# The second weight of each expert as one transfer of 4 MB instead of two of 2 MB

**Profile.** One profiled execution on the slowest core, in us unless ns is written; L12 is line 12 of the kernel. 1 busy time (PEld: TensorE's weight loads), 2 busy tenths in 40 slices (PEclk: granted clock), 3 DMA queues, 4 the chain that ended last, 5 costly groups with the idle time before them and its releaser, 6 DMA issues.

```text
span 1585.8 us, 31267 instructions
## 1 busy us (share of the span) xinstructions
PE 1536.8 (97%) x13039; PEld 806.9 (51%) x13040; DVE 511.7 (32%) x941; ACT 247.1 (16%) x509; POOL 311.4 (20%) x449
## 2 busy tenths in 40 slices
PE   7999999999999999999999999999999999999993
PEld 4655555665445533355556656655565344433331
DVE  4104555242435442233224222422242223222322
ACT  4213434233422100001000100010001000100001
POOL 2000002341100202122212221221222122221111
PEclk9999999999999999999999999999999999999996
DMA  8121130521261699999999999999999999999985
GB/s 237 27 67 41 40 80 27 170 79 30 66 263 53 252 393 400 410 415 414 409 411 415 415 408 412 415 414 408 411 415 416 406 413 416 414 409 409 417 338 176
DMA packets 108446, 468.17 MB, mean 295 GB/s; under 512 B 29591, under 2 KB 71615, under 8 KB 83794
## 3 DMA queue, kind: packets, MB, share of 16 engines
q1 hardware_dynamic: 94610, 446.55, 70.0%
q0 software_dynamic: 13792, 21.00, 6.0%
HBM read 452.41 MB, written 19.29 MB: 297 GB/s over the span
## 4 chain that ended last, share of the span: by engine, by line
PE 80%; DMA 15%; DVE 2%; issue 1%; ACT 1%; DVEq 0%; PEld 0%; SPq 0%; POOL 0%; ACTq 0%; PEldq 0%; POOLq 0%
PE ps L1625 34%; DMA ring<-in_expert_w 14%; PE ps L1220 12%; PE ps L1643 11%; PE ps L1367 7%; PE ps L1647 5%; PE ps L1557 4%; PE ps L1352 2%; PE ps L1329 2%; PE ps L1339 1%; ACT mixT L1023 1%; PE ps L1507 0%; PE ps L1619 0%; PE ps L1531 0%; PE ps L1229 0%
## 5 line engine op out<-in xcount | busy, mean ns | idle before, releaser
L1625 PE MATMUL ps<-ring,oT_fox 128*32 128x512 f32 x6144 | 673.3, 594 | 3.1 <-DMA ring<-in_expert_w 3.1
L1625 PEld LDWEIGHTS ps<-ring,oT_fox 128*32 128x32 f32 x6144 | 314.1, 110 | 339.5 <-issue 164.2
L1643 PE MATMUL ps<-ring,hT 128*32 128x512 f32 x2048 | 298.7, 596 | 3.2 <-DMA ring<-in_expert_w 3.2
L2183 DVE TENSOR_TENSOR mixT<-ps,mask 128x768 f32<-128x768 f32 x64 | 61.0, 952 | 679.4 <-PE ps L1625 679.4
L1647 PE MATMUL ps<-ring,hT 128*32 128x256 f32 x2048 | 190.3, 381 | 0.0
L1647 PEld LDWEIGHTS ps<-ring,hT 128*32 128x32 f32 x2048 | 105.9, 110 | 115.1 <-issue 64.1
L1367 PE MATMUL ps<-hT,ring 128*128 128x512 f32 x304 | 137.0, 597 | 0.0
L1147 ACT ACTIVATE mixT<-mixT 128x768 f32<-128x768 f32 x32 | 27.0, 845 | 616.8 <-DVE mixT L2187 578.6
L1643 PEld LDWEIGHTS ps<-ring,hT 128*32 128x32 f32 x2048 | 90.9, 110 | 37.7 <-DMA ring<-in_expert_w 3.6
L843 POOL DMA_INDIRECT oT_nsa<-table,pc x93 | 99.9, 1074 | 47.4 <-POOL pc L838 28.0
L1220 PE MATMUL ps<-hT,ring 128*128 128x512 f32 x208 | 90.4, 594 | 0.2 <-ACT hT L953 0.2
(11 more groups left out here) (303 smaller groups left out, 1150.2 us busy)
## 6 DMA issues: line engine op xcount, KB each, us to landing
ring<-in_expert_w SPq DMA_DIRECT2D x192, 2048.0 KB
ring<-in_w_in SPq DMA_DIRECT2D x28, 512.0 KB, 4.7
ring<-in_w_out SPq DMA_DIRECT2D x8, 512.0 KB, 8.5
ring<-in_w_in SPq DMA_DIRECT2D x1, 2144.0 KB, 12.5
xs<-in_x SPq DMA_DIRECT2D x4, 512.0 KB, 5.1
ring<-in_w_in SPq DMA_DIRECT2D x8, 256.0 KB, 3.6
ring<-in_w_proj_nsa SPq DMA_DIRECT2D x16, 128.0 KB, 3.0
ring<-in_w_proj_fox SPq DMA_DIRECT2D x8, 256.0 KB, 3.2
```

The lines of the kernel that those rows point to most:

```text
L1625: ins = pe.matmul(wide(ps[TG * j:TG * j + TG, g, :]), xT[b][:, g, c, :], up_slab(c, j), start=(c == 0), stop=(c == NK - 1), tile_position= ...
L1643: pe.matmul(ps[TG * q:TG * q + TG, 4, :], gT[b][:, q // 2, c, :], ring[:, NK + j, at:at + 512], start=False, stop=(c == NK - 1), tile_posi ...
L2183: return dve.tensor_tensor(to, half, b_up[:, 256 * n:256 * n + 256].unsqueeze(1).broadcast_to([P, NG, 256]), ALU.add)
```

**Starting point.**

| what | value |
|---|---|
| time, median of 3 runs | 1587.13 us (1586.44 to 1589.32) |
| the profiled execution's own time | 1587.47 us, span 1585.8 us |
| PE busy | 1536.8 us, 97% of the span |
| first product, L1625 | 6144 matmuls, 673.3 us, 594 ns each |
| second product, L1643 and L1647 | 2048 of 596 ns and 2048 of 381 ns, 298.7 and 190.3 us |
| expert weights | 192 transfers of 2048 KB |
| chain that ended last | PE 80%, DMA 15%, DVE 2% |

**Computes.**

```python
def expert_block(args):
    xb, e = args
    hc = xb @ w1[e] + b1[e]
    gt = jnp.minimum(hc[:, :D_FF], SWIGLU_LIMIT)
    up = jnp.clip(hc[:, D_FF:], -SWIGLU_LIMIT, SWIGLU_LIMIT)
    glu = gt * jax.nn.sigmoid(SWIGLU_ALPHA * gt)
    return ((up + 1.0) * glu) @ w2[e] + b2[e]
...
out = jnp.zeros((T + 1, D), y.dtype).at[buf_tok].add(y)[:T]
```

**Modification.** The two transfers of `w2` become one. It copies the 4 MB of an expert's second weight, 32 KB contiguous in memory to each partition, into slots 8 to 11. It is issued when all four slots have been read (`w2_used` at 4 more per expert), and the second product waits for it once, ahead of its first slot. The transfers of `w1` stay as they are. The bytes and the matmuls are the same.

```diff
--- before.py
+++ after.py
@@ -458,7 +458,7 @@
         consts2 = sem("consts2")
         table_stored = sem("table_stored")
         idx_ready = sem("idx_ready")
-        slabs_loaded = [sem("slabs_loaded%d" % b) for b in range(6)]
+        slabs_loaded = [sem("slabs_loaded%d" % b) for b in range(NK // 2 + 1)]
         w1_used = sem("w1_used")
         w2_used = sem("w2_used")
         now_ready = sem("now_ready")
@@ -619,14 +619,17 @@
 
             def load_pair(e, u):
 
-                if u < NK // 2:
-                    src = expert_w1[0].rearrange("e (p u c) n -> e p u (c n)", p=P, c=2)
-                else:
-                    src = expert_w2[0].rearrange("e (p u c) n -> e p u (c n)", p=P, c=4)
-                at = u % (NK // 2)
-                src = src[bass.ds(e, 1), :, at, :] if not isinstance(e, int) else src[e:e + 1, :, at, :]
+                src = expert_w1[0].rearrange("e (p u c) n -> e p u (c n)", p=P, c=2)
+                src = src[bass.ds(e, 1), :, u, :] if not isinstance(e, int) else src[e:e + 1, :, u, :]
                 sp.dma_start(ring[:, 2 * u:2 * u + 2, :].rearrange("p c n -> p (c n)"), src.rearrange("e p n -> (e p) n"))\
                   .then_inc(slabs_loaded[u], 16)
+
+            def load_second(e):
+
+                src = expert_w2[0].rearrange("e (p c) n -> e p (c n)", p=P)
+                src = src[bass.ds(e, 1), :, :] if not isinstance(e, int) else src[e:e + 1, :, :]
+                sp.dma_start(ring[:, NK:NK + 4, :].rearrange("p c n -> p (c n)"), src.rearrange("e p n -> (e p) n"))\
+                  .then_inc(slabs_loaded[NK // 2], 16)
 
             def store_table(t):
                 sp.wait_ge(x_normed, NT + t + 1)
@@ -650,8 +653,7 @@
             store_table(NT - 1)
             sp.wait_ge(xg_loaded[0], 16)
             store_x2(NT - 1)
-            for u in range(NK // 2, 6):
-                load_pair(0, u)
+            load_second(0)
 
             def load_w1(e):
                 for u in range(NK // 2):
@@ -659,9 +661,8 @@
                     load_pair(e, u)
 
             def load_w2(e):
-                for u in range(2):
-                    sp.wait_ge(w2_used, 4 * (e - 1) + 2 * u + 2)
-                    load_pair(e, NK // 2 + u)
+                sp.wait_ge(w2_used, 4 * (e - 1) + 4)
+                load_second(e)
 
             load_w1(1)
             with sp.Fori(1, E - 1) as e:
@@ -1681,7 +1682,7 @@
                 else:
                     pe.wait_ge(idx_ready, 6)
                 pe.wait_ge(pick_down_ready, e + 1)
-                down(b, lambda s: pe.wait_ge(slabs_loaded[(NK + s) // 2], 16 * e + 16) if s % 2 == 0 else None,
+                down(b, lambda s: pe.wait_ge(slabs_loaded[NK // 2], 16 * e + 16) if s == 0 else None,
                      lambda s, ins: ins.then_inc(w2_used, 1))
 
             pe.wait_ge(count_taken, 1)
```

**After the run.** Run time went up by 0.97%.

The changed kernel takes 1601.47 us (median of 6 runs, 1599.9 to 1603.5) against 1586.89 us before (6 runs, 1583.89 to 1589.32): 14.6 us more, ratio 1.0097 with a 95% interval of 1.0084 to 1.0110. The lines move by one: the first product is now L1626, the second L1644 and L1648.

What follows compares the result with a forecast made beforehand. The prediction took TensorE and the DMA queue as nearly equal limits, the transfers slightly longer at 32.25 us an expert. One-time costs of 4 + 5 + 5.3 + 4 = 18 us gave 1605 us, range 1594 to 1613.

Steps and rivals of the forecast that it cites:

- the term for a queue that runs dry early: Early in the run, before a backlog exists, the later refill was to cost about 4 us, paid once.
- the term for the larger last transfer: At the last expert, 4 MB instead of 2 MB must land: 4 to 5 us more, counted as 4.
- Two limits that almost touch: Where the change acts, TensorE needs 31.47 us per expert and the transfers 32.25 us, so both are fully busy.
- no loss of rate in the steady stretch: In the steady stretch the delays hide behind a never-empty queue; the period stays near 32.25 us, TensorE only waits earlier.
- The last refill leaves 5.3 us later: At the end, with nothing else queued, the last second-weight refill waits for the whole second product: 5.3 us.
- the 14 of the sum: Landing of the last 4 MB: 10.00 us as the 2 MB took, plus 4 us for the rest.
- 5 us for waiting for the whole weight in the product before the last: The second product before the last waits for its whole 4 MB weight: 5 us, paid once.
- the 9 of the sum: Delay up to the second product before the last: 4 us from the early dry queue plus 5 us whole-weight wait.
- The way out that the prediction named: Not slower only if faster 32 KB rows ended TensorE's waits (3 us) and the last 4 MB landed early: some 1586 us.

**Why the prediction was right, and which of its terms missed.**

The prediction was 1605 us, range 1594 to 1613, slower; measured were 1601.47 us against 1586.89. The main cause is the last expert: its second weight is asked for later and must land whole, with no product left to hide it. With this last weight alone brought back in two halves, and 31 experts left as changed, the kernel took 1588.7 us, 4.2 us more than the kernel before in the same set of runs (1584.5); the whole change cost 14.6 us in its own set. So about 10 of the 14.6 us hang on one transfer. That the total came within 4 us is in part luck, as errors of both signs offset each other: the term for a queue that runs dry early was 4 us instead of 2.0 and a gain was missing, while the term for the larger last transfer was 4 us instead of 6.0.

- **Two limits that almost touch, and no loss of rate in the steady stretch: right.** The prediction said that the time from one expert to the next stays near 32.25 us because the queue never empties. From 640 to 1500 us the DMA share is 1.02 before and after. By the starts of the transfers in the chain of waits, one expert takes (1484.83 - 938.46) / 17 = 32.14 us in the changed kernel. TensorE only begins to wait earlier: the first transfer that it waits for is issued at 938 us instead of 1211, and its waits up to the last expert grew from 3.1 to 8.2 us in all.
- **The last refill leaves 5.3 us later: right.** It is issued 10.70 us after the second product before the last begins; in the kernel before, and with the last weight in halves, 5.55 us after: 5.15 us.
- **The larger last transfer adds 4 us: mis-sized, because its base was one sample.** The prediction added to a landing of 10.00 us, read from the one execution that was profiled. With the same two halves at the end of the otherwise changed kernel the first landed 7.1 us after its issue, and 8.0 us in the kernel before with only the refill made later. The 4 MB took 13.08 us, not the 14 of the sum: 3.1 us more than the sample, but 6.0 us more than the 7.1. It is the bytes and not the form: two transfers of 2 MB issued together took 13.30 us. The Trainium skill, page "DMA: Bandwidth & Descriptors", section "Anatomy of one DMA — SWDGE (gpsimd) path", fits a transfer issued by GpSimd as 2.0 us plus the bytes at 436 GB/s; an estimate by it for these, issued by SyncE, is 6.8 us for 2 MB and 11.6 us for 4 MB. The landings in the traces are 0.3 to 3.2 us longer than that (7.1 to 10.0 us for 2 MB, 13.08 us for 4 MB).
- **The end in one sum.** From the start of the second product before the last to the end of the last one, the changed kernel took 36.2 us, with the last weight in halves 24.1. The 12.1 us are 5.15 of later issue, 6.0 of longer landing, and 0.9 because the last product took 12.42 us instead of 11.48 from the landing on. After the longer pause its first eight matmuls took 1.93 us instead of 1.07; while TensorE was idle, between 1550 and 1560 us, the granted clock was 0.56, near the lower of its two levels (1.2 of 2.4 GHz).
- **4 us where the queue runs dry early: too high.** With only the issue made later, the second product before the last started 2.0 us later than before. The gap is real (342 GB/s from 580 to 600 us against 390) and was not given back.
- **5 us for waiting for the whole weight in the product before the last: a little low.** With only that wait it started 6.4 us later, some 0.6 of which come from the test kernel's own order (it also put the bias matmuls behind the wait). The later issue and the wait together gave 8.1 us, near the 9 of the sum; but in the changed kernel itself the product started only 5.3 us later.
- **What the prediction did not have: the form of the transfer gives something back.** With both moments as in the change but two transfers of 2 MB, that product started 8.1 us later than before; with the one transfer of 4 MB only 5.3 us later. One expert took 32.21 us with two ((1488.07 - 908.25) / 18) against 32.14 with one; the other traces agree (32.18 to 32.23 with 2 MB throughout, 32.11 with only the last weight in halves). 0.07 us over 18 experts is 1.3 us, and the bias matmuls, behind the wait in that kernel too, make some 0.6. The rest of the 2.8 us is not explained. The times point the same way (ratio to before 1.0132 with two, 1.0097 with one), but their intervals overlap and they are from different sets of runs.
- **The way out that the prediction named**, rows of 32 KB so fast that all waits vanish, was far off: between 640 and 1440 us the 410 to 413 GB/s of before became 412 to 414.

**What to carry to other kernels.**

A coarser handshake on a stream that saturates the DMA queue costs most where the queue has no backlog: here 4 to 5 us up to the last expert, 2 of them from a gap at the start, and about 10 us at the last expert. If a stream uses large transfers, split the last one, so that its first part is issued and used early; that took the price from 14.6 to 4.2 us. Halves throughout, as before, stayed the fastest. A landing time read from one profiled execution can be off by 3 us (10.0 against 7.1); look for a second instance of it before a sum rests on it.

**What the runs showed of the hardware that had not been expected.**

With the second weight in rows of 32 KB, the small transfers that share the DMA engines take longer. The transfers of GpSimd (`x<-hT,v_win`), between 640 and 1480 us, in the kernel before, with a median of 13.6 us from issue to landing:

```profile
x<-hT,v_win POOLq DMA_INDIRECT x52, 13.6
```

and in the changed kernel:

```profile
x<-hT,v_win POOLq DMA_INDIRECT x52, 17.5
```

With the moments of the change but two transfers in rows of 16 KB it is 13.8 us, with the last weight alone in halves 17.5, so it goes with the form of the transfer and not with the waits. The queue that carries the weights moved the same 446.55 MB in 90002 packets instead of 94610, 144 fewer per expert: packets grew with the rows. The gathers' own time on GpSimd grew with it, from 1074 to 1308 ns each. The Trainium skill, "DMA: Bandwidth & Descriptors", section "Queues, rings and completion order", says that a DMA engine changes between queues only at the end of a packet. The packet counts and the longer landings agree with it, though no trace here shows the order inside one engine. No price of it shows in this kernel: between 530 us and the end TensorE waited for no gather.

What remains open is why the first half of the last weight took 10.00 us in the profiled execution before and 7.1 us in the same form later. In the 7.08 us after its issue the DMA engines moved about as much in both (324 and 336 GB/s), so a lower rate overall was not the reason.
